# Weights in device memory: one contiguous block per transfer, or one long row per partition

## The chip, the cores and the metric

The kernel runs on all 8 cores of one Trainium2 chip. The metric is the device time in microseconds of the slowest core. The profile shows one execution of the program, taken on the slowest of its cores (core 1), and the trace holds all eight.

## What is computed

One layer of a streaming encoder on x of shape (1, 256, 2048) in float32: an RMS norm, one combined projection, an mLSTM head group beside a differential attention head group, an output projection, and then a SwiGLU. Cut to what matters:

```python
h = rms_norm(x, norm1_w)
p = h @ w_in                                  # (2048, 6152)
y_m = mlstm(p[mLSTM columns]); y_a = diff_attention(p[attention columns])
x = x + concat(y_m, y_a) @ w_out              # (2048, 2048)
h = rms_norm(x, norm2_w)
x = x + (silu(h @ w_gate) * (h @ w_up)) @ w_down   # 2048 -> 5632 -> 2048
```

Only 256 tokens pass through these matrices, so nearly every byte that a core reads is a weight that it uses once.

## The kernel before

The eight cores work on four chunks of 64 tokens, two cores (a "side" each) to a chunk. No core talks to another. Each reads its own copy of nearly the whole set of weights, and writes 128x512 elements of the output.

The weights of one side are laid out by the host (`_stream`) as 348 blocks of 128 partitions x 1024 floats, in the order of use. Two blocks make a group: 128 partitions x 8,192 B = 1 MB. On the core, groups lie in a ring of 15 slots (`ring`) and four spare slots (`spare`, memory that the first stages need for something else), 19 MB in all.

`plan()` (L117) fixes at build time which groups travel together. It gives a list `TRANSFERS`, in order of use: 52 transfers of one group and 61 of two neighbouring groups (2 MB, 16,384 B on each partition). The last two single groups are loaded in smaller pieces from another tensor (`single`), so 50 of one group and 61 of two come from the tensors in question. For each transfer the plan holds its slot, the group whose use frees that slot (`after`), and `place`, its running number among the transfers of its size.

The host function `packed(count)` (L1167) writes all transfers of one size into one tensor: `weights` for one group, `wide` for two. Each transfer is one block there, `[place, partition, row]`, with the 128 rows of a transfer one behind another without a gap, and transfer after transfer. The transfers of either kind therefore are each a contiguous 1 MB or 2 MB of memory.

On the core SyncE issues all of them, in the order of the plan. `load()` (L299) waits until `group_used` says that the slot is free (`sp.wait_ge`), and then issues one DMA for the whole transfer (L304). TensorE adds to `group_used` when it has used a group. The start (L316 to L324) puts the four pieces of x between the first eight groups; group 0 comes as two DMAs of 4,096 B on each partition (L319, L320). All these DMAs have one queue, and nothing but SyncE's own waits stands between them. The TensorE waits for a group by the semaphore of its slot, at the first matmul that reads it (`landed(g)`).

From about 125 us on the transfers are almost all of 2 MB. From about 245 us on the kernel is in the SwiGLU, where matmuls of L385 read the ring.

Of the kernel before, what the change touches and what calls it, by code (L numbers as in the profile page):

```python
# [28 lines left out]
P = 128  # L29
# [18 lines left out]
CH = 2 * NG  # L48
# [7 lines left out]
LATE = 6  # L56
G_FIRST = 4
SPARE = 4


C_MQ, C_MK, C_MV, C_MO, C_IF = 0, 512, 1024, 2048, 3072
# [20 lines left out]
def used_after(block):  # L82

    return block // 2
# [5 lines left out]
def plan():  # L90


    bases = {1: list(range(RING + SPARE)), 2: list(range(0, RING - 1, 2)) + list(range(RING, RING + SPARE, 2))}
    freed = [-1] * RING + [(used_after(B_MO) - 1, used_after(B_MV))[n // 2] for n in range(SPARE)]
    uses, place, out, g = [0] * (RING + SPARE), {1: 0, 2: 0}, [], 0
    while g < GROUPS_W:
# [66 lines left out]
def block_kernel(nc, x_win, consts, weights, wide, single, out):  # L163
    ctx = ExitStack()
    with ctx:
        def sb(name, shape, parts=P, dt=F32, stack=ctx):
            return stack.enter_context(nc.sbuf_tensor(name, [parts] + shape, dt))
# [9 lines left out]
        s = Signals(*[ctx.enter_context(nc.semaphore(n)) for n in SIGNALS])  # L177
        x_landed = [ctx.enter_context(nc.semaphore(f"x_landed{b}")) for b in range(4)]
        w_landed = [ctx.enter_context(nc.semaphore(f"w_landed{r}")) for r in range(RING + SPARE)]

# [8 lines left out]
        first.close()  # L189
        spare = sb("spare", [SPARE, 2, CH])  # L190

# [95 lines left out]
        def slots(n, count):  # L287

            return ring[:, n:n + count] if n < RING else spare[:, n - RING:n - RING + count]

        def slot(g):

            return slots(AT[g].slot + g - AT[g].group, 1)[:, 0]

        def landed(g):

            return w_landed[AT[g].slot], 16 * (AT[g].uses + 1)

        def load(sp, t):  # L299

            if t.after >= 0:
                sp.wait_ge(s.group_used, t.after + 1)
            source = {1: weights, 2: wide}[t.count][t.place]
            sp.dma_start(slots(t.slot, t.count), source.rearrange("p (g b n) -> p g b n", g=t.count, b=2)).then_inc(w_landed[t.slot], 16)  # L304

        def x_block(t, k):
# [6 lines left out]
        @block.sync  # L313
        def _(sp):

            for b in range(XB):  # L316
                sp.dma_start(xn[:, b], x_win[b]).then_inc(x_landed[b], 16)
                if b == 0:
                    sp.dma_start(slot(0)[:, 0], weights[0, :, 0:CH]).then_inc(s.first_landed, 16)  # L319
                    sp.dma_start(slot(0)[:, 1], weights[0, :, CH:2 * CH]).then_inc(landed(0)[0], 16)  # L320
                for g in range(max(1, X_GROUPS * b), X_GROUPS * (b + 1)):
                    load(sp, AT[g])
                if b == 1:
                    sp.dma_start(par[:, R_PAD:], consts[:, R_PAD:]).then_inc(s.late_landed, 16)  # L324
            for t in TRANSFERS:
                if 4 * X_GROUPS <= t.group < SINGLE // 2:
                    load(sp, t)
            for n in range(SINGLE, BLOCKS - 1):
                if n % 2 == 0:
                    sp.wait_ge(s.group_used, AT[n // 2].after + 1)  # L330
                sp.dma_start(slot(n // 2)[:, n % 2], single[n - SINGLE]).then_inc(single_landed[n - SINGLE], 16)
            for j in range(2):

                c = slice(NG * j, NG * (j + 1))
                sp.dma_start(slot(GROUPS_W - 1)[:, 1, c], single[3 + j, :, 0:NG]).then_inc(single_landed[3 + j], 16)
            for j in range(2):
                cols = slice(FS * j, FS * (j + 1))
                sp.wait_ge(s.out_ready, j + 1)
                sp.dma_start(out[:, cols], result[:, cols]).then_inc(s.out_stored, 16)
            sp.wait_ge(s.out_stored, 32)  # L340
# [803 lines left out]
def _tiles(w, rows=None):  # L1144

    t = w.reshape(-1, P, w.shape[1])
    return t if rows is None else t[rows]


def _stream(a, side):  # L1150


    w_in = np.roll(a["w_in"], -CH * side, axis=0)

    def cols(c, n):
        return _tiles(w_in[:, c:c + n])

    mqk = np.concatenate([cols(C_MK, NG), cols(C_MQ, NG)], axis=2)
    aqk = np.stack([cols(C_AK, CH).reshape(-1, 2, P, CH), cols(C_AQ, CH).reshape(-1, 2, P, CH)], axis=1).reshape(-1, P, CH)
    own_first = np.roll(a["w_out"], -CH * side, axis=1)  # L1160
    w_out = _tiles(own_first, OUT_ROWS).reshape(KT, P, 2, CH).transpose(0, 2, 1, 3).reshape(-1, P, CH)
    ff = [_tiles(np.roll(a[n], -CH * side, axis=0), FF_ROWS).reshape(KT, P, 2, SLICES, FS) for n in ("w_gate", "w_up")]
    ff = np.stack(ff, axis=4).transpose(3, 0, 1, 2, 4, 5).reshape(-1, P, CH)
    down = _tiles(a["w_down"][:, CH * side:CH * (side + 1)], DOWN_ROWS)
    blocks = np.concatenate([aqk, mqk, cols(C_MO, CH), cols(C_AV, CH), w_out[:KT - LATE], cols(C_MV, CH),
                             w_out[KT - LATE:], ff, down])
    def packed(count):  # L1167

        part = [blocks[2 * t.group:2 * (t.group + count)].transpose(1, 0, 2).reshape(P, -1) for t in TRANSFERS
                if t.count == count and t.group < SINGLE // 2]  # L1170
        return np.stack(part)

    single = np.zeros((5, P, CH), blocks.dtype)
    single[:3] = blocks[SINGLE:-1]
    single[3:, :, :NG] = blocks[-1].reshape(P, 2, 2, FS).transpose(2, 0, 1, 3).reshape(2, P, NG)
    return packed(1), packed(2), single
# [46 lines left out]
```

## Time and profile before

| | us |
|---|---|
| time before, median of 2 runs | 567.89 (566.93 to 568.84) |
| the profiled execution | 566.7 |
| its span on core 1, the slowest | 564.8 |
| spans of the eight cores | 562.0 to 564.8 |
| TensorE busy | 470.7 (83% of the span) |
| VectorE / ScalarE busy | 91.1 / 91.5 |
| DMA queue of SyncE: bytes, share of the 16 DMA engines' time | 185.02 MB, 97.7% |

The span runs from the first to the last instruction of a core; the time of the execution is 1.9 us longer than the longest span, and the median of the runs 1.2 us above this execution. A share of a DMA queue is the time that its packets took, as a part of what 16 DMA engines have in the span.

### The profile page before, as it was taken

How to read it: one execution, taken by the hardware profiler on the slowest of the kernel's cores; microseconds unless marked ns; L12 is line 12 of the kernel's file. 1: busy time of each engine (PE TensorE's matmuls, PEld its weight loads, DVE VectorE, ACT ScalarE, POOL GpSimd, SP SyncE). 2: the span in 40 equal slices, each digit the busy share in tenths (PEclk: the TensorE clock that was granted, in tenths of full speed). 3: DMA queues.
4: the chain of work that ended last, by engine and by line, in shares of the span. 5: the costliest groups of instructions: out<-in, count | busy, mean ns of one | idle time of the engine just before them, and what ended most of it. 6: DMA issues, size and time to landing. Idle time of an engine off the chain costs nothing.

```text
span 564.8 us, 5172 instructions; the slowest of 8 cores (562.0 to 564.8 us)
## 1 busy us (share of the span) xinstructions
PE 470.7 (83%) x2240; PEld 223.4 (40%) x2240; DVE 91.1 (16%) x205; ACT 91.5 (16%) x179; POOL 4.4 (1%) x18
## 2 busy tenths in 40 slices
PE   5999999999999999796677666668767878768696
PEld 5667669974865653231122121112212222212121
DVE  3354437384031001100000000000000000000001
ACT  3365354343515210200000000000000000000000
POOL 3000000000000000000000000000000000000000
PEclk9999999999999999898898998889787777887879
DMA  8999999999999999999999999999999999999993
GB/s 243 328 336 328 334 331 336 336 331 328 335 349 319 334 342 338 339 327 336 342 338 342 334 347 334 340 331 343 336 335 341 342 335 341 339 343 336 338 315 128
DMA packets 18023, 185.40 MB, mean 328 GB/s; under 512 B 2128, under 2 KB 2512, under 8 KB 3920
## 3 DMA queue, kind: packets, MB, share of 16 engines
q1 hardware_dynamic: 17856, 185.02, 97.7%
q8 instruction: 18, 0.29, 0.2%
q10 hardware_dynamic: 144, 0.05, 0.0%
q14 instruction: 5, 0.04, 0.0%
HBM read 184.80 MB, written 0.26 MB: 328 GB/s over the span
## 4 chain that ended last, share of the span: by engine, by line
PE 67%; DMA 19%; another core or an unknown queue 10%; DVE 1%; ACT 1%; SPq 1%; issue 1%; DVEq 0%
PE bank L385 40%; DMA ring<-wide 8%; DMA ring<-single 7%; PE bank L502 5%; PE bank L514 5%; DMA ring<-weights 4%; PE bank L458 2%; PE bank L426 2%; PE bank L429 2%; PE bank L430 2%; PE bank L412 2%; PE bank L392 1%; PE bank L414 1%; PE bank L415 1%
## 5 line engine op out<-in xcount | busy, mean ns | idle before, releaser
L385 PE MATMUL bank<-ring,work 128*64 128x512 f32 x692 | 185.5, 683 | 51.3 <-DMA ring<-wide 50.8
L385 PEld LDWEIGHTS bank<-ring,work 128*64 128x64 f32 x692 | 51.5, 153 | 177.8 <-issue 97.5
L385 PE MATMUL bank<-spare,work 128*64 128x512 f32 x184 | 58.8, 790 | 28.4 <-DMA spare<-wide 26.5
L840 ACT ACTIVATE work<-bank 128x256 f32<-128x256 f32 x11 | 4.2, 385 | 262.0 <-PE bank L385 262.0
L385 PEld LDWEIGHTS bank<-spare,work 128*64 128x64 f32 x184 | 15.3, 174 | 67.8 <-issue 32.5
L895 DVE TENSOR_TENSOR w_lo<-ring,w_hi 128x1024 fp32r<-128x1024 f32 (+1 forms) x32 | 30.4, 955 | 38.9 <-ACT w_hi L706 38.8
L1131 DVE TENSOR_TENSOR work<-work,bank 128x256 f32<-128x256 f32 x11 | 4.6, 421 | 174.6 <-ACT work L840 174.6
L706 ACT ACTIVATE w_hi<-ring 128x1024 fp32r<-128x1024 f32 (+1 forms) x32 | 26.4, 842 | 30.7 <-PE bank L430 18.5
L385 PE MATMUL bank<-ring,taps 128*64 128x512 f32 x128 | 29.7, 600 | 0.0
L426 PE MATMUL bank<-w_hi,ht_hi 128*128 128x512 f32 x64 | 26.1, 408 | 3.4 <-DVE w_lo L895 3.4
L502 PE MATMUL bank<-pt,xn 128*128 128x256 f32 x128 | 28.7, 382 | 0.0
L514 PE MATMUL bank<-ring,work 128*64 128x256 f32 x240 | 26.7, 380 | 0.0
L502 PEld LDWEIGHTS bank<-pt,xn 128*128 128x128 f32 x128 | 24.0, 190 | 5.9 <-issue 2.8
L429 PE MATMUL bank<-w_hi,ht_lo 128*128 128x512 f32 x64 | 25.1, 392 | 0.0
L430 PE MATMUL bank<-w_lo,ht_hi 128*128 128x512 f32 x64 | 25.0, 391 | 0.0
L385 PE MATMUL bank<-ring,heads 128*64 128x512 f32 x96 | 21.3, 593 | 0.0
L514 PEld LDWEIGHTS bank<-ring,work 128*64 128x64 f32 x240 | 17.0, 137 | 9.1 <-issue 0.8
L1124 DVE COPY work<-bank 128x256 f32<-128x256 f32 x11 | 4.7, 424 | 95.5 <-PE bank L392 95.5
L412 PE MATMUL bank<-ht_hi,w_hi 128*128 128x256 f32 x64 | 19.4, 304 | 0.1
L415 PE MATMUL bank<-ht_hi,w_lo 128*128 128x256 f32 x64 | 18.1, 282 | 0.0
L414 PE MATMUL bank<-ht_lo,w_hi 128*128 128x256 f32 x64 | 18.1, 282 | 0.0
L800 ACT ACTIVATE work<-bank,par 128x256 f32<-128x256 f32 x32 | 13.4, 471 | 27.2 <-PE bank L502 27.2
(194 smaller groups left out, 311.1 us busy)
## 6 DMA issues: line engine op xcount, KB each, us to landing
ring<-wide SPq DMA_DIRECT2D x48, 2048.0 KB, 54.2
ring<-weights SPq DMA_DIRECT2D x47, 1024.0 KB, 31.3
spare<-wide SPq DMA_DIRECT2D x13, 2048.0 KB, 52.7
xn<-x_win SPq DMA_DIRECT2D x4, 512.0 KB, 14.8
spare<-weights SPq DMA_DIRECT2D x2, 1024.0 KB, 49.3
ring<-single SPq DMA_DIRECT2D x3, 512.0 KB, 42.1
ring<-weights SPq DMA_DIRECT2D x2, 512.0 KB, 8.2
ring<-single SPq DMA_DIRECT2D x2, 256.0 KB, 33.6
```

Of the source, the lines that this page charges most:

```text
L385: mm = pe.matmul(dst[halves[h], :], lhs, w[:, NG * h:NG * (h + 1)], start=first, stop=last, skip_group_check=True)
L412: pe.matmul(dst, w_hi[:, c], ht_hi[:, k, :], start=k == 0 and b % 2 == 0, stop=False, skip_group_check=True)
L414: pe.matmul(dst, w_hi[:, c], ht_lo[:, k, :], start=False, stop=False, skip_group_check=True)
L415: mm = pe.matmul(dst, w_lo[:, c], ht_hi[:, k, :], start=False, stop=k == KT - 1, skip_group_check=True)
L426: mm = pe.matmul(dst[:], ht_hi[:, k, own_t], w_hi[:, c], start=k == 0, stop=False)
L429: pe.matmul(dst[:], ht_lo[:, k, own_t], w_hi[:, c], start=False, stop=False)
L430: mm = pe.matmul(dst[:], ht_hi[:, k, own_t], w_lo[:, c], start=False, stop=k == KT - 1)
L502: mm = pe.matmul(bank[2 + i % 2][:, SEQ * j:SEQ * (j + 1)], x_block(t, k), pt[:, t, SEQ * kind:SEQ * (kind + 1)], start=j == 0 and t == 0, ...
L514: mm = pe.matmul(dst[halves[h], DV * j:DV * (j + 1)], gs[kind][:, k, o:o + T], w[:, NG * h + DV * j:NG * h + DV * (j + 1)], start=k == 0 a ...
L706: act.activation(w_hi[:, at:at + cols], slot(g)[:, block % 2, 0:cols], ACT.Copy).then_inc(s.hi_done, 1)
L800: a = act.activation(gs[kind][:, k, :], bank[2 + i % 2][:, SEQ * j:SEQ * (j + 1)], ACT.Copy, scale=par[:, R_N1 + k:R_N1 + k + 1])
L895: dve.tensor_tensor(w_lo[:, at:at + cols], slot(block // 2)[:, block % 2, 0:cols], w_hi[:, at:at + cols].bitcast(F32), ALU.subtract).then_ ...
```

## The change

Each of the two tensors becomes an array of 128 rows, one per partition. A row holds that partition's pieces of all transfers of the size, one behind another, and 1,024 floats (4,096 B) of zeros at its end. A transfer is now a slice of columns: 128 pieces of 8,192 B or 16,384 B, whose starts lie one pitch apart. The pitch of `weights` goes from 8,192 B to 50 x 8,192 + 4,096 = 413,696 B, that of `wide` from 16,384 B to 61 x 16,384 + 4,096 = 1,003,520 B. Nothing else is changed: neither the plan, the order, the sizes, the waits, the slots nor the instructions that compute.

```diff
+PITCH = 1024
@@ load()
-            source = {1: weights, 2: wide}[t.count][t.place]
+            row = 2 * CH * t.count
+            source = {1: weights, 2: wide}[t.count][:, row * t.place:row * (t.place + 1)]
             sp.dma_start(slots(t.slot, t.count), source.rearrange("p (g b n) -> p g b n", g=t.count, b=2)).then_inc(w_landed[t.slot], 16)
@@ SyncE, first block
-                    sp.dma_start(slot(0)[:, 0], weights[0, :, 0:CH]).then_inc(s.first_landed, 16)
-                    sp.dma_start(slot(0)[:, 1], weights[0, :, CH:2 * CH]).then_inc(landed(0)[0], 16)
+                    sp.dma_start(slot(0)[:, 0], weights[:, 0:CH]).then_inc(s.first_landed, 16)
+                    sp.dma_start(slot(0)[:, 1], weights[:, CH:2 * CH]).then_inc(landed(0)[0], 16)
@@ packed(count)
         part = [blocks[2 * t.group:2 * (t.group + count)].transpose(1, 0, 2).reshape(P, -1) for t in TRANSFERS
                 if t.count == count and t.group < SINGLE // 2]
-        return np.stack(part)
+        return np.concatenate(part + [np.zeros((P, PITCH), blocks.dtype)], axis=1)
```

## Rows read from the trace of the kernel before

**Rows 1.** Spans and granted TensorE clock of the cores (part of the list).
```profile
core 0: 562.8 us, clock 0.902
core 1: 564.8 us, clock 0.903
...
core 7: 562.0 us, clock 0.923
```

**Rows 2.** The page, DMA by 40 equal slices of 14.1 us: busy share, GB/s, packets.
```profile
DMA  8999999999999999999999999999999999999993
GB/s 243 328 336 328 334 331 336 336 331 328 335 349 319 334 342 338 339 327 336 342 338 342 334 347 334 340 331 343 336 335 341 342 335 341 339 343 336 338 315 128
...
q1 hardware_dynamic: 17856, 185.02, 97.7%
```

**Rows 3.** Core 1 by stretches: length, busy and instructions per engine, PEclk, DMA share, GB/s.
```profile
40.00:110.00 70.00, 69.94 (x443) 56.82 (x442) 34.65 (x67) 30.41 (x48) 0.00 (x0) 1.00 1.00 333
125.00:240.00 115.00, 111.21 (x644) 62.02 (x640) 18.65 (x57) 33.14 (x70) 0.00 (x0) 0.99 1.00 335
245.00:520.00 275.00, 203.71 (x738) 57.12 (x736) 9.30 (x22) 4.23 (x11) 0.00 (x0) 0.84 1.00 339
520.00:562.00 42.00, 33.73 (x128) 9.00 (x124) 0.94 (x2) 0.00 (x0) 0.00 (x0) 0.82 0.81 275
```

**Rows 4.** The chain that ended last, in order of time: start us, us, what.
```profile
194.82 13.99 PE bank L514 x128
...
244.15 47.54 DMA ring<-wide
...
522.39 37.46 DMA ring<-single
```

**Rows 5.** Waits of SyncE: line, whom it waited for, us in total, times, longest us.
```profile
SPq L304 <- PE bank L385: 294.3, 67, 12.9
SPq L304 <- PE bank L514: 45.5, 8, 19.7
```

**Rows 6.** Issues of L304 between 158 and 159 us: duration ns, start, time to landing.
```profile
L304 SPq DMA_DIRECT2D ring<-wide x1: 328/328/328, 158.3 to 158.3; - x1
...
DMA to landing us min/median/max: 13.8/13.8/13.8
```

**Rows 7.** DMA issues on the page: count, KB each, median us from issue to landing.
```profile
ring<-wide SPq DMA_DIRECT2D x48, 2048.0 KB, 54.2
ring<-weights SPq DMA_DIRECT2D x47, 1024.0 KB, 31.3
spare<-wide SPq DMA_DIRECT2D x13, 2048.0 KB, 52.7
...
spare<-weights SPq DMA_DIRECT2D x2, 1024.0 KB, 49.3
...
ring<-weights SPq DMA_DIRECT2D x2, 512.0 KB, 8.2
```

**Rows 8.** DMA of core 1, 40 to 100 us: packets, MB, share (1 MB transfers only).
```profile
q1 hardware_dynamic: 2731, 19.89, 100.0%
```

**Rows 9.** The same, core 1, 300 to 400 us (nearly all 2 MB transfers).
```profile
q1 hardware_dynamic: 2463, 33.78, 100.0%
```

**Rows 10.** The same on core 0, 300 to 400 us.
```profile
q1 hardware_dynamic: 2459, 33.72, 100.0%
```

**Rows 11.** DMA of core 1, 3 to 9 us, 40 slices of 0.15 us; then q1.
```profile
DMA  9999977999999940000069999970249954679999
GB/s 361 383 413 377 372 264 251 328 109 137 109 191 82 55 27 0 0 0 0 27 109 164 191 191 191 164 55 27 82 137 191 164 219 191 246 328 382 437 437 410
...
q1 hardware_dynamic: 310, 1.14, 92.7%
```

**Rows 12.** GB/s of core 1 in 40 slices of 0.6 us, 135 to 160 us.
```profile
GB/s 249 341 419 315 341 236 393 393 288 315 393 393 367 262 367 393 315 315 288 367 419 367 236 288 341 341 301 354 354 315 315 315 380 393 288 328 341 380 341 315
```

## The prediction

> **What bounds the kernel now.** I read the spans of the cores first, then the DMA lines of the page, then the stretches, and last the chain and SyncE's waits. The eight cores end within 2.8 us of each other [rows 1], so there is no single late core, and core 1 can stand for all. The page shows TensorE busy for 83% of the span, which alone would point there. The DMA lines say otherwise: the 16 DMA engines are at 9 tenths or more in every slice but the first and the last, at 315 to 349 GB/s [rows 2]. A transfer is under way from the first microsecond to the last weight. In the stretches one sees two regimes. Until about 240 us TensorE is busy all the time (69.94 of 70, 111.21 of 115) and the DMA engines are too; from 245 to 520 us TensorE has 203.71 of 275 us, the DMA engines still 1.00 [rows 3]. The chain agrees: before 244 us it runs through matmuls, then jumps to a transfer of 47.54 us, later to one of 37.46 us that begins at 522.39 and leads into the end [rows 4]. So the end is set by the bytes and their rate.
>
> SyncE does wait, for long sums [rows 5], but these waits cost something only where the DMA queue runs dry. It comes nearest to that at 158.3 us: the 2 MB issued then land after 13.8 us [rows 6], of which their own bytes take 2.097 MB / 335 GB/s = 6.3 us (rate from [rows 3]). Some 7.5 us of older work stood in the queue. After 245 us the median time to landing is above 50 us [rows 7]: the queue is full with all that the ring can hold. So TensorE never starves the DMA queue now, and a microsecond lost in the transfers is lost at the end, wherever it falls. A microsecond gained is gained too, up to 7.5 us before 158 us.
>
> **The change, part by part.**
>
> The instructions. The 49 whole transfers of one group, the 61 of two and the two halves of group 0 [rows 7] stay as many DMAs, in the same order, behind the same waits; an issue takes 328 ns on SyncE as before [rows 6], beside 6 us of transfer. Nothing is moved past a queue, no wait is added, and the compute engines get the same work: 0 us.
>
> The packets. A partition's piece is contiguous before and after, 8,192 B or 16,384 B. The 2,731 packets between 40 and 100 us carry 19.89 MB, which is 7.3 KB each, the small ones that end a DMA among them [rows 8]; so a packet is a whole piece, and there is no run across two partitions that the change could break. 49 x 128 + 61 x 128 = 14,080 packets stay 14,080, or 880 for each of 16 DMA engines. Bytes read: 50 x 1.049 + 61 x 2.097 = 180.4 MB as before; the 4,096 B at a row's end are never read: 0 us.
>
> The addresses. This alone is new. Where a DMA engine found its next piece 8 or 16 KB further on, it now finds it 413,696 or 1,003,520 B further on. What a start at a distant place costs, or what it saves if neighbouring places got in each other's way, the trace of before does not show directly, since all its large transfers are contiguous. So I bound it from both sides, first with the base. By q1's bytes the 1 MB transfers run at 19.89 / 60 = 331.5 GB/s [rows 8] and the 2 MB ones at 33.78 / 100 = 337.8 GB/s [rows 9]. The 180.4 MB thus take 52.4 / 331.5 + 127.9 / 337.8 = 158.2 + 378.7 = 536.9 us of the 564.8; what is left is x, the constants, the start and the tail.
>
> A lower bound. The best slice of the page moved 349 GB/s for 14 us [rows 2]. If the new addresses let every slice be like it, the weights take 180.4 / 349 = 516.8 us, 20.1 us less. Until 158 us the gain would be 5.8 us, under the 7.5 us of lead, so nothing is given back to TensorE. Slices of 0.6 us reach 419 GB/s [rows 12], so the DMA engines themselves can go faster and are held up for moments. By what, the rows can't say. It may be the total demand of cores that read from one memory (cores 0 and 1 both move 33.7 to 33.8 MB in the same 100 us [rows 9, 10]), which new addresses do not lessen, or pieces that meet in one part of the memory, which they might.
>
> An upper bound, by two rows. Near: the cost of a start. A piece of 8,192 B takes 8,192 x 16 / 331.5 = 395.4 ns on its DMA engine, one of 16,384 B 776.1 ns; two of the first are 14.7 ns longer than one of the second. That is what one more start costs where the next piece adjoins. If the jump costs the same once more, it is 880 x 14.7 ns = 12.9 us. Far: the pieces of group 0 are the only large ones with gaps between them (4,096 B at a pitch of 8,192 B). They run in the first microseconds, where q1's 310 packets took 16 x 6 x 0.927 us / 310 = 287 ns each [rows 11], against 4,096 x 16 / 331.5 = 198 ns. 89 ns on each of 880 would be 78 us, a time near 646 us. I don't take this row as a price: it holds a pause of 0.6 us with next to no transfer at all, constants and pieces of x, and a start-up of eight cores at once.
>
> I take 0. The measured case nearest to a steady stream is the middle of the kernel. There the 16 DMA engines of each core already read at many places at a time, in pieces of at most 16 KB. Doubling the length of a piece (and with it the distance between the DMA engines' places) changed the rate by 1.9% (331.5 to 337.8), so the addresses have little hold on it; the near bound is the most that this row supports.
>
> A rule speaks against a gain. The Trainium skill, page "HBM Reference", section "Specifications (TRN2)", gives each core about 358 GB/s of the memory that it shares with one neighbour. By that the two cores are at 94% of the whole now, and even a perfect layout would make the weights 180.4 / 358 = 503.9 us, an end that no slice here shows. A second rule bears on the pad: page "DMA: Bandwidth & Descriptors", section "Latency and other measured facts", says that row pitches at large powers of two slow copies down, and that a pad of 4 KiB or contiguous tiles bring the full rate. The new pitches are 101 x 4,096 and 245 x 4,096 B, the old tiles contiguous, so by it both kernels run at full rate and the sum changes by 0; no run so far shows a pitch of either kind.
>
> The sum: 564.8 + 0 + 0 + 0 = 564.8 us of span, 566.7 us for that execution, and 567.9 us beside the median, which is 1.2 us above it.
>
> **The rivals.**
>
> *The jump costs time (slower).* Mechanism: every piece begins in a part of the memory that the DMA engine did not just read, so the first bytes come later, and the 880 pieces of each DMA engine add up, since that queue is never empty. For it: the start of a piece already costs 14.7 ns; nothing hides it, as the DMA engines are at 1.00. Against it: several pieces are in the memory's hands at once, and each piece lasts 395 or 776 ns, long beside a late first byte. With one start's price more, 564.8 + 12.9 + 1.9 + 1.2 = 581 us. It decides from 2% of 567.9, 11.4 us, which is 12.9 ns per piece.
>
> *The spread helps (faster).* Mechanism: before, the 16 DMA engines of a core all read within one block of 1 or 2 MB, at distances that are powers of two; if they often meet in one part of the memory, the pad and the long pitches part them. For it: moments at 419 beside moments at 236 GB/s [rows 12]. Against it: the mean is the same within 1 GB/s on cores 0 and 1 [rows 9, 10], and steady over long stretches (335 and 339 in 115 and 275 us) [rows 3], which looks like a limit, not like luck. At the best slice's rate it gives 564.8 - 20.1 + 1.9 + 1.2 = 548 us. It decides from 11.4 us, that is from 180.4 / 525.5 = 343 GB/s for all weights.
>
> *The pieces are cut (the change doesn't do what it says; slower).* If a source with gaps made the DMA break pieces into halves, 880 further starts at 14.7 ns at least give 581 us again. The existing halves of group 0, with gaps, are single pieces, so this has little chance.
>
> **How the numbers follow.** The forecast, no change within 2%, gets 0.60: both bounds are reached only if the addresses matter more than any steady row shows. Its own range is 560 to 577 us. The jump gets 0.18 and the cut 0.02, the spread 0.20. A difference under 2% is about what a measurement of this kernel can't tell from none. So faster 0.20, same 0.60, slower 0.20. The range reaches from the faster case, somewhat short of its 548, to just past the slower case's 581: 552 to 584 us; outside it I leave 0.08 below and 0.10 above, the last for the far bound.
>
> **What would show each step right or wrong.** Packets of q1 should be 17,856 within a few; more means a cut. The 2 MB stretch (300 to 400 us) should move 33.8 MB; 33.2 MB or less is the jump, 34.3 or more the spread. If the jump costs a fixed price per piece, the 1 MB stretch (40 to 100 us) must lose about twice as large a part as the 2 MB one (14.7 of 395 against 14.7 of 776 ns); an equal part in both speaks for a memory that gives less altogether. The time to landing at 158 us says how much lead is left: if the transfers get faster by over 7.5 us by then, it falls to 6 us and the rest of that gain is lost to TensorE. The prediction is wrong if the rate of these stretches changes by over 2%, and its reasoning is wrong if the rate changes and the end does not follow.

## The result, and the profile after

The changed kernel takes 566.16 us in the median against 567.82 us: ratio 0.9963, 95% interval 0.9949 to 0.9977. That is some 2 us less, far under 2%, but clear of no change. The medians are over all runs and the ratios over the fast ones alone, since in some executions of either kernel the cores of one die show a lower granted clock and end some 3% later.

Spans and granted clock of the cores in the profiled execution of the changed kernel, which answer to [rows 1]:

```profile
core 0: 560.6 us, clock 0.904
core 1: 561.5 us, clock 0.917
...
core 7: 564.5 us, clock 0.946
```

The slowest core is now core 7. Its page, DMA by 40 slices and q1, as [rows 2]:

```profile
DMA  7999999999999999999999999999999999999995
GB/s 222 326 338 331 338 330 336 335 336 334 334 333 340 331 333 333 334 327 334 355 331 339 336 330 324 334 339 330 346 326 337 341 334 333 339 334 341 345 332 185
...
q1 hardware_dynamic: 17856, 185.02, 97.6%
```

The 17,856 packets and 185.02 MB are the same to the digit: no piece is cut. The last two slices moved 332 and 185 GB/s; before they were 315 and 128 [rows 2], though on core 1. The stretches of core 7, columns as in [rows 3]:

```profile
40.00:110.00 70.00, 69.93 (x440) 56.70 (x439) 34.92 (x67) 29.91 (x49) 0.00 (x0) 1.00 0.99 335
125.00:240.00 115.00, 111.21 (x644) 62.18 (x642) 19.33 (x58) 33.78 (x72) 0.00 (x0) 0.99 1.00 334
245.00:520.00 275.00, 191.45 (x740) 55.62 (x738) 9.30 (x22) 4.22 (x11) 0.00 (x0) 0.90 0.99 336
520.00:562.00 42.00, 30.77 (x128) 8.40 (x124) 1.27 (x3) 0.00 (x0) 0.00 (x0) 0.95 0.88 301
```

The long stretches are no faster (335, 334, 336 against 333, 335, 339); the last 42 us are (301 against 275 GB/s, DMA share 0.88 against 0.81). That sets core 7 beside core 1. Over all eight cores the mean from 250 to 500 us went from 338.9 to 337.8 GB/s, and that of the last 42 us from 275 to 285. So on this chip the gain is at the end. The stretch from 540 to 562 us in slices of 0.55 us shows it. First the kernel before, core 1:

```profile
DMA  7999698999998999998987767553321111110000
GB/s 268 357 298 372 253 432 298 328 313 246 283 238 328 313 272 324 324 365 220 313 298 283 294 257 305 231 223 156 138 86 74 45 56 56 45 56 22 19 0 0
```

and the changed kernel, core 1 as well (540 to 562 us):

```profile
DMA  8989999999999899997999988865331000018400
GB/s 283 387 298 372 372 402 313 372 298 357 343 305 298 290 395 313 320 343 261 372 387 253 272 313 324 313 272 201 123 123 45 19 0 0 0 35 274 168 0 0
```

Read the digits from the left. Before, the share falls to 1 tenth and stays there for six slices, 3.3 us, at some 50 GB/s. At 339 GB/s for 16 DMA engines, or 21 GB/s each, that is two or three that still work off their part, while the rest have nothing left to do. In the changed kernel that plateau is gone on core 1 (the digits 1, 8, 4 near the end are the output's stores). It is not gone on every core. Core 7, the slowest of the changed kernel, still has four slices at 1 and 2 tenths, and this execution ends only 0.4 us before that of the kernel before (566.3 against 566.7 us):

```profile
DMA  9899799999698999999998999999885421120000
GB/s 417 313 357 402 268 343 328 357 343 387 238 387 298 357 357 387 261 283 290 320 380 313 328 410 331 302 302 276 268 339 216 190 86 56 48 78 30 4 0 0
```

The trace has one more thing to say on this. The queue's 124 DMAs end in 1,984 packets of 4 B, which is 16 each, and each DMA raises its semaphore 16 times; I take one for each DMA engine that has done its share. The time from the first to the sixteenth, which I call the spread, tells how far apart the DMA engines are. Its median per core over the transfers that landed from 440 to 520 us was 5.8 to 11.0 us before (mean 8.8) and 3.3 to 5.9 us after (mean 4.6). It builds up along the kernel: for the transfers that landed from 20 to 80 us it is 2.7 us before and 2.0 after, for those from 500 to 560 us 9.5 and 5.1 (means of eight cores). A group can be used only when the last engine is done, and the last weights wait for the one that lags most.

### The profile page after: what moved, and what is told of

Read it like the earlier page. It is cut to its first block, busy times and chain, and to the rows that moved or that the text cites. A ratio compares the mean times of both kernels' runs of the same rounds, so it can differ in the third digit from the quotient of the medians.

```text
span 564.5 us, 5172 instructions; the slowest of 8 cores (559.8 to 564.5 us)
## 1 busy us (share of the span) xinstructions
PE 455.3 (81%) x2240; PEld 221.7 (39%) x2240; DVE 91.1 (16%) x205; ACT 91.3 (16%) x179; POOL 4.4 (1%) x18
## 3 DMA queue, kind: packets, MB, share of 16 engines
q1 hardware_dynamic: 17856, 185.02, 97.6%
## 4 chain that ended last, share of the span: by engine, by line
PE 65%; DMA 19%; another core or an unknown queue 12%; DVE 1%; ACT 1%; SPq 1%; issue 1%; DVEq 0%
PE bank L387 39%; DMA ring<-wide 9%; DMA ring<-single 7%; PE bank L504 5%; PE bank L516 5%; DMA ring<-weights 4%; PE bank L460 2%; PE bank L428 2%; PE bank L431 2%; PE bank L432 2%; PE bank L414 2%; PE bank L416 1%; PE bank L417 1%; PE bank L394 1%
## 5 line engine op out<-in xcount | busy, mean ns | idle before, releaser
L387 PE MATMUL bank<-ring,work 128*64 128x512 f32 x692 | 176.0, 653 | 66.2 <-DMA ring<-wide 63.9
L387 PEld LDWEIGHTS bank<-ring,work 128*64 128x64 f32 x692 | 50.2, 148 | 184.8 <-issue 91.4
L387 PE MATMUL bank<-spare,work 128*64 128x512 f32 x184 | 52.8, 720 | 28.4 <-DMA spare<-wide 25.3
L516 PEld LDWEIGHTS bank<-ring,work 128*64 128x64 f32 x240 | 17.0, 137 | 9.1 <-issue 0.8
```

Of the source, the lines that this page charges most:

```text
L387: mm = pe.matmul(dst[halves[h], :], lhs, w[:, NG * h:NG * (h + 1)], start=first, stop=last, skip_group_check=True)
L516: mm = pe.matmul(dst[halves[h], DV * j:DV * (j + 1)], gs[kind][:, k, o:o + T], w[:, NG * h + DV * j:NG * h + DV * (j + 1)], start=k == 0 a ...
```

## The experiments

Each is timed against the kernel before on its own chip (561 to 563 us there), and the ratio is to that. Experiments 1 to 4 ran on a second chip, 5 to 8 on a third, 9 to 12 on a fourth and 13 to 16 on a fifth. "Spread" is the mean over the eight cores, for transfers that landed from 440 to 520 us. The unchanged kernel, timed again as experiments 5 and 15, came out at 1.0025 and 1.0014, so a difference of 0.2% between two programs means nothing.

**1. Is it the pad?** `PITCH = 0` in the changed kernel.

> The changed kernel with nothing added to the pitch: 409,600 and 999,424 B instead of 413,696 and 1,003,520 B. Theory evenness: the gain of 1.7 us (567.8 to 566.2) comes from the last microseconds, where fewer and fewer of the 16 DMA engines still work. A partition's pieces no longer lie at one and the same place modulo 1 or 2 MB in every transfer, so no DMA engine is slow all the time. The pad has no part in that: ratio to before 0.996 as with the pad, DMA share in the last 42 us above 0.82. Theory pad (pieces of several DMA engines met in one part of the memory, and the 4,096 B part them): ratio 1.00 or above.

Measured 0.9938 (0.9916 to 0.9960), spread 3.1 us. The pad is not what gains.

**2. Contiguous blocks with a gap.** Each transfer stays one block; `GAP = 9` rows follow it.

```diff
+            source = {1: weights, 2: wide}[t.count][t.place, 0:P * row]
...
+        return np.concatenate([blocks_flat, np.zeros((len(part), GAP * 2 * CH * count), blocks.dtype)], axis=1)
```

> The kernel before, every transfer still one contiguous block of 1 or 2 MB, but 9 rows (9 x 8,192 or 9 x 16,384 B) left empty behind each block. Theory evenness: this alone makes a partition's place modulo 1 or 2 MB move from transfer to transfer, so the DMA engines end closer together as in the changed kernel: ratio 0.996, full rate until later in the last 22 us. Theory distance (long distances between the pieces of one transfer matter): ratio 1.000, as before.

Measured 0.9972 (0.9949 to 0.9994), spread 4.4 us. At first sight this was evenness by moving places.

**3. Pitches of powers of two.** `PITCH = {1: 14 * 2048, 2: 3 * 4096}` floats.

> The changed kernel with pitches of powers of two: 64 x 8,192 = 524,288 B and 64 x 16,384 = 1,048,576 B. Now all 128 pieces of one transfer lie at the same place modulo 512 KB or 1 MB, though that place moves from transfer to transfer. Theory evenness alone: all DMA engines are treated alike, ratio 0.996. Theory meeting pieces (the memory has parts that the pieces of one transfer then share): the rate in the middle falls, ratio above 1.02; by the Trainium skill, page DMA: Bandwidth & Descriptors, section Latency and other measured facts, copies at a pitch of 512 KiB ran at 207 of 214 GB/s and at 2 MiB at 164, which by itself would be 3% and more.

Measured 694 us in the profiled execution against 563, 23% slower; the six executions lie between 691 and 731 us, with a median of 715, 27% slower. DMA of core 7, 300 to 400 us, to be held against [rows 9]:

```profile
DMA  9899789899978899899999999999999999999999
GB/s 288 275 249 301 236 275 269 275 269 295 282 275 311 301 262 269 242 256 275 249 262 229 262 269 236 262 256 242 262 262 262 236 288 249 256 249 262 269 249 265
...
q1 hardware_dynamic: 1890, 26.44, 96.0%
```

26.44 MB where 33.78 moved before (on core 1 of the first chip): the DMA engines are nearly as busy (96.0% against 100.0%), with 22% fewer bytes. Over all eight cores and against experiment 1 on the same chip, the loss is 25% from 40 to 110 us, at the pitch of 524,288 B (252.8 against 335.5 GB/s), and 19% from 250 to 500 us, at 1,048,576 B (277.4 against 344.4). By the Trainium skill, page "DMA: Bandwidth & Descriptors", section "Latency and other measured facts", row pitches at large powers of two slow copies between tensors in device memory. The trace agrees in direction, but its loss at 524,288 B, 25%, is far above the page's 207 of 214 GB/s at 512 KiB, and the measurement decides.

**4. Only the 2 MB transfers by partition.**

```diff
+            source = weights[t.place] if t.count == 1 else wide[:, row * t.place:row * (t.place + 1)]
```

> Only the 2 MB transfers (127.9 of 180.4 MB) are laid out by partition, with the pad; the 1 MB ones stay contiguous blocks. Theory evenness: the lag between DMA engines that counts at the end is what has built up since, mostly in the 2 MB stage, so most of the gain is there: ratio 0.996 to 0.998. If the 1 MB stage carries the gain: ratio 1.000.

Measured 0.9938 (0.9919 to 0.9957), spread 3.4 us, the ratio of experiment 1 on the same chip: the whole gain is there without the 1 MB transfers.

**5 to 8. One chip for both kernels.** The kernel before, the changed kernel, the changed one with `PITCH = 0`, and experiment 2 with `GAP = 128`.

> The kernel before once more, unchanged, so that its trace and those of the next three come from one chip. Ratio to before 1.000, with an interval of some 0.2% to each side. Theory evenness: the spread between the first and the last of the 16 DMA engines to finish one transfer grows along the kernel, to 8 to 10 us in the last 80 us, as in the first trace; the DMA engines' busy time summed over 16 is about the same as in the other layouts.

> The changed kernel once more, on the chip of the three others. Theory evenness: ratio 0.994 to 0.997, spread at the end 3 to 5 us.

> The changed kernel without the 4,096 B, beside the one with them on the same chip. If the pad costs something at these pitches, this one is faster than the changed kernel by up to 0.3% (0.9938 against 0.9963 on two different chips); if that was the chip, both have the same ratio.

> As the experiment with a gap of 9 rows behind each contiguous block, but with 128 rows: blocks start 2 MB and 4 MB apart instead of 1 MB and 2 MB. A gap again, but a partition's pieces now stay at the same place modulo 2 and 4 MB in every transfer. Theory evenness by moving places: no gain, ratio 1.000, spread at the end 8 to 10 us as in the kernel before. Rival, that any distance between transfers helps: 0.997 and a spread of 3 to 5 us as with 9 rows.

Measured 1.0025 (0.9997 to 1.0052), 0.9928 (0.9907 to 0.9949), 0.9933 (0.9912 to 0.9955) and 0.9975 (0.9955 to 0.9994). With and without the pad the changed kernel is the same. Cores of the kernel before, this time:

```profile
core 0: 561.8 us, clock 0.869
core 1: 559.5 us, clock 0.877
core 2: 553.5 us, clock 0.913
```

and of the changed one:

```profile
core 0: 552.8 us, clock 0.890
core 1: 553.9 us, clock 0.896
core 2: 553.1 us, clock 0.909
```

The kernel before loses most on core 0 (9.0 us), whose spread was 13.9 us, and least on core 2 (0.4 us, spread 6.5). Its profiled execution, 563.6 us, was the longest of the six that its ratio rests on (from 559.0 us), so the two traces lie 7.8 us apart where the ratios say 4. DMA of core 0 in slices of 0.625 us from 535 us on, before:

```profile
DMA  8999998799998999998776443321111112100000
GB/s 301 380 406 380 328 328 295 288 393 341 347 367 347 331 344 344 295 305 298 285 279 272 190 180 134 125 92 79 59 52 52 52 52 72 49 10 0 0 0 20
```

and changed:

```profile
DMA  9999999998999997764221000380000000000000
GB/s 406 354 354 328 354 367 288 374 334 308 321 341 308 344 256 292 308 262 187 115 79 39 0 0 0 129 277 13 0 0 0 0 0 0 0 0 0 0 0 0
```

Before, the way down from under 8 tenths to nothing takes 16 slices, 10 us, after 7 slices, some 4 us. Core 0 ran at 341 GB/s from 250 to 500 us in the kernel before and at 343 in the changed one. Here the mean of the eight cores rose too, from 342.3 to 343.8 GB/s, while from 40 to 110 us it fell from 338.3 to 334.9. That fall is the price of a jump: a piece of 8,192 B takes 131,072 / 334.9 = 391.4 ns instead of 387.4, so 4 ns for each of the 392 such pieces of a DMA engine, 1.6 us. The packets show where it lies. The pieces themselves take 387 ns in the mean in both kernels; what is new is idle time between them, a DMA share of 0.99 instead of 1.00. On the first chip the share fell alike (0.999 to 0.991), but the pieces got 2 ns shorter, and the rate stayed (334.0 and 333.8 GB/s).

The gap of 128 rows broke the theory of moving places: no place moved modulo 2 MB, yet the ratio fell, and the spread was 5.5 us, not 8 to 10.

**9 to 12. The pad at a power of two, and what shifts.** `PITCH = {1: 14 * 2048 + 1024, 2: 3 * 4096 + 1024}`; experiments 2 and 8 again; and zeros only ahead of the first block:

```diff
+            at = AHEAD * 2 * CH * t.count + size * t.place
+            source = {1: weights, 2: wide}[t.count][at:at + size]
```

> The layout with pitches of 524,288 and 1,048,576 B, which ran at 270 GB/s instead of 337 and took 27% longer, with the 4,096 B of the change added to each pitch. Theory meeting pieces: the 4,096 B part the pieces of one transfer, the full rate comes back, ratio 0.993 to 0.998 as for the change. Rival, that long pitches of this size are slow with or without a pad: ratio above 1.1.

> Contiguous blocks with 9 empty rows behind each, once more, beside the same with 128 rows and with rows only ahead. Theory moving places: ratio 0.997 or less, spread between first and last DMA engine near the end 4 to 5 us (4.4 as the mean over cores at the first time).

> Contiguous blocks with 128 empty rows behind each, once more: 0.9975 and a mean spread of 5.5 us at the first time, where moving places had predicted 1.000 and 8 to 10. If the distance between transfers counts and not whether the places move modulo a power of two, both come back so; if the first value was chance: 1.000 and 8 us or more.

> The kernel before with contiguous blocks right behind one another, but 9 rows (72 KB and 144 KB) of zeros ahead of the first block of each tensor, so that all places are shifted and none moves. If what counts is that a DMA engine's places change from transfer to transfer in a new way: no effect, ratio 1.000, spread 8 to 10 us. Rival, that the tensors' starts (against each other or against the neighbour core's) were unlucky: ratio 0.997 and a spread of 4 to 6 us.

Measured 0.9921 (0.9892 to 0.9949), 0.9949 (0.9929 to 0.9969), 0.9970 (0.9950 to 0.9990) and 0.9957 (0.9934 to 0.9980). The gap of 128 rows gains again, if little, with a spread of 7.0 us. The first, core 2, 300 to 400 us, to be held against core 7 in experiment 3:

```profile
q1 hardware_dynamic: 2499, 34.36, 99.7%
```

So 4,096 B bring back the full rate (34.36 MB where 26.44 had moved; over eight cores 343.3 GB/s from 250 to 500 us where it was 277.4). That is what the pad is good for, and the pitches of the change don't need it. The last one says that a shift of the start alone gains some 0.4% (spread 5.4 us).

**13 to 16. Which shift?** Rows of zeros behind the last block alone (the first line), or ahead of the first and behind the last so that each tensor grows by a whole block (the second); then the kernel before and experiment 12 again.

```diff
+AHEAD, BEHIND = 0, 9
...
+AHEAD, BEHIND = 9, 119
```

> The kernel before with 9 rows of zeros behind the last block of each tensor. Inside a tensor all stays where it was; only the tensors laid out after it in memory (the other one, and those of a neighbour core) start elsewhere. Theory start of tensors against each other: ratio 0.996, spread near the end 4 to 6 us. Theory own place: ratio 1.000, spread 8 to 10 us.

> 9 rows of zeros ahead of the first block and 119 behind the last, in each tensor, so that its length grows by a whole block of 1 or 2 MB and the starts of all tensors against each other stay the same modulo that. Only the place of each piece against such a boundary is shifted. Theory own place: ratio 0.996, spread 4 to 6 us. Theory start of tensors against each other: ratio 1.000, spread 8 to 10 us.

> The kernel before, unchanged, a third trace. If its spread is a property of the layout: 8 to 10 us again (8.8 and 9.2 so far) and ratio 1.000. If it is chance from execution to execution: it may be 4 to 6 us, as in the shifted ones.

> The kernel before with 9 rows of zeros ahead in each tensor, once more. If shifting the start alone brings the gain: ratio 0.994 to 0.998 and a spread of 4.5 to 6.5 us, as at the first time (0.9957 and 5.4).

Measured 0.9958 (0.9938 to 0.9978), 0.9957 (0.9937 to 0.9977), 1.0014 (0.9993 to 1.0035) and 0.9976 (0.9956 to 0.9995). Both theories had one of the first two at 1.000, and neither was; and the kernel before itself had a spread of only 6.3 us in this execution. So neither the start of tensors against each other nor the place of a piece modulo a block is the cause by itself. Both theories also take for granted how the tensors lie in memory, and no trace shows an address.

The profiled executions together, but for that of experiment 3. "this run" is the time of the execution, "GB/s" the rate from 250 to 500 us. "sd" is the standard deviation, in ns, of the time of one piece of 16,384 B in the same stretch. "spread" is that near the end, "4 MB left" the time at which all but the last 4 MB of weights had come, "last" the end of the last piece of weights, and "way down" what lies between. All but the time are means over eight cores, and sd, spread and the last three are worked out from the packets' and semaphores' times in the traces:

```
                        chip  ratio   this run  GB/s   sd   spread  4 MB left  last   way down
before                  1     1       566.7     338.9  216  8.8     540.9      557.3  16.4
changed                 1     0.9963  566.3     337.8  196  4.6     541.7      556.0  14.3
changed, no pad         2     0.9938  559.5     344.4  178  3.1     535.9      549.6  13.7
only 2 MB by partition  2     0.9938  558.5     344.0  187  3.4     535.8      549.0  13.2
blocks, 9 rows gap      2     0.9972  560.8     342.9  229  4.4     537.5      551.2  13.7
before again            3     1.0025  563.6     342.3  212  9.2     535.7      551.9  16.2
changed again           3     0.9928  555.8     343.8  184  3.6     533.2      546.9  13.7
changed, no pad, again  3     0.9933  556.0     344.4  179  3.7     532.6      546.6  14.0
blocks, 128 rows gap    3     0.9975  557.2     342.5  216  5.5     535.1      549.2  14.2
powers of two with pad  4     0.9921  556.2     343.3  188  4.2     534.3      548.0  13.7
blocks, 9 rows again    4     0.9949  558.1     342.8  225  5.2     535.0      549.2  14.2
blocks, 128 rows again  4     0.9970  558.6     343.1  212  7.0     535.3      550.3  14.9
rows ahead only         4     0.9957  558.4     343.1  214  5.4     534.6      549.1  14.4
before, third           5     1.0014  558.5     342.8  212  6.3     534.9      550.0  15.1
rows ahead only, again  5     0.9976  558.4     343.3  214  4.9     533.7      547.9  14.2
rows behind only        5     0.9958  558.8     342.8  218  6.3     534.7      549.7  15.0
rows ahead and behind   5     0.9957  557.9     343.5  217  5.9     534.5      549.1  14.6
```

Laid out by partition, the spread is 3.1 to 4.6 us in six executions. In blocks it is 4.4 to 9.2 us in eleven, and the unchanged kernel has the three of 8.8, 9.2 and 6.3. On the third and the fourth chip the time of an execution follows its spread from the largest to the smallest; on the fifth, where the times differ by 0.9 us, it does not. The way down gets shorter with the spread, from 16 to 14 us.

Two effects seem to add up. In every block layout, shifted or not, the time of one piece varies by 212 to 229 ns; laid out by partition it varies by 178 to 196 ns, so the long hold-ups get milder, and a shift of blocks has no part in that. Yet a shift narrows the spread too. The ratios go the same way on the second to the fourth chip: 0.995 to 0.998 for shifted blocks, 0.992 to 0.994 for rows by partition. On the third chip the changed kernel has its last 4 MB to go some 2.5 us earlier than the kernel before, and wins another 2.5 us in them. On the first chip it wins only in them, 2.1 us, and is 0.8 us late until then. No variant is shown to beat the changed kernel: the five at 0.992 to 0.994 lie within each other's intervals.

## Why the prediction was wrong

*The forecast.* No change, 567.9 us, was meant as nothing that can be measured. The time of 566.16 lies inside the range and inside the case's own 560 to 577, which are wide beside what came. But the ratio's interval ends at 0.9977, so there is a gain, some 2 us on the first chip and 4 us (0.7%) on the third. That a difference under 2% can't be told from none was wrong too: the interval is 0.14% to each side.

*What held.* The bound: the bytes and their rate. The instructions, packets and bytes did not change (17,856, 185.02 MB). The lead at 158 us all but stayed: one 2 MB issue at 159.0 us on core 7 landed after 12.5 us, against 13.8 on core 1 [rows 6]. The middle ran within 1% of its old rate, so "the addresses have little hold on it" was right for the rate, at these pitches. Core 7 moved 20.04 MB from 40 to 100 us and 33.33 MB from 300 to 400 us, beside 19.89 and 33.78 MB of core 1 [rows 8, 9], and reached the sign of neither rival. The statement was too wide, though: at pitches of powers of two they have a hold of 19 to 25%.

*The step that failed* is the one that set up the sum: "what is left is x, the constants, the start and the tail", taken as the same before and after. The tail was a term of the addresses. The sum divided all bytes by a rate of 16 DMA engines together, but the end belongs to the one that lags most. The last digit [rows 2] and the 0.81 of the last stretch [rows 3] pointed there. The packets give a way down of 16.4 us, where 4 MB at 339 GB/s need 12; the prediction set no price on that, and named no sign for an end that moves while the rate stays. The changed kernel takes 2.1 us less there, on the first chip more than the whole of the gain in the last landing (557.3 to 556.0 us). On the third chip that is half of it. The other half came earlier, so the zero that the prediction put on the stream was off there too, if by little: 342.3 to 343.8 GB/s from 250 to 500 us.

*The rivals.* The jump does cost, but some 4 ns per piece, not the 12.9 ns at which it would have decided. The DMA share from 250 to 500 us, the mean of eight cores, fell from 1.00 to 0.994 on the first chip and 0.995 on the third, which is 4 to 5 ns of 776; in return the pieces got 2 ns shorter on the first chip (772 to 770) and 8 ns on the third (765 to 757). The near bound's 14.7 ns mixes in such hold-ups: the quickest 5% of the pieces of the kernel before take at most 309 and 611 ns on every core, and by these one more start costs 2 x 309 - 611 = 7 ns. The far bound of 89 ns falls, as far as one row of a start-up can say: from 3 to 9 us core 7 now takes 16 x 6 x 0.883 / 368 = 230 ns for a packet, less than the 287 from [rows 11], although the pieces of group 0 now lie 413,696 B apart:

```profile
q1 hardware_dynamic: 368, 1.38, 88.3%
```

The rival of the faster case (*the spread helps*) named pieces that get in each other's way, which the milder hold-ups fit but do not prove, and the wrong quantity. It priced a higher common rate, 349 GB/s where 337.8 ran, 3% more; the rate of the 2 MB stage went down by 0.3% on the first chip and up by 0.4% on the third. It did not price the evenness among the DMA engines. The cut did not happen.

*A sum.* The 5.8 us that the lower bound gives until 158 us come to some 7 us by the prediction's own rates (1 MB transfers to about 125 us, 2 MB ones behind). That is still under the 7.5 us of lead, and nothing hangs on it.

*What stays open.* That by-partition layouts keep the DMA engines closer together, and make the long hold-ups of a piece milder, is what the traces show; why is not settled. Three causes were put to the test, and each failed in its plain form: places that move modulo 2 MB (the gap of 128 rows), the tensors' starts against each other (rows ahead and behind gained as well), the place of a piece against a boundary (rows behind gained as well). The unchanged layout in 50 and 61 exact blocks is a little worse than every other one but that of experiment 3, and its spread varies from one execution to the next (8.8, 9.2, 6.3 us). That the lag causes the whole time lost is argued from where the time goes, not shown: no run makes one DMA engine late and leaves the rest.

## What to carry to other kernels

Where a kernel is bound by one long stream, look at how it ends: the DMA share in fine slices of the last 20 us shows whether the DMA engines finish together, and the mean rate in the middle does not. Keep row pitches away from powers of two such as the 524,288 and 1,048,576 B of experiment 3, or add 4,096 B. At the other pitches tried here, rows far apart read as fast as contiguous blocks within 1%, with pieces of 8 or 16 KB. An average that is the same can still hide a late engine, so price the tail as a term of its own.

## What the runs showed of the hardware

Four things I had not expected. Pitches of 524,288 and 1,048,576 B cost 25% and 19% of the rate over eight cores, and 4,096 B more on each give it back (277.4, then 343.3 GB/s from 250 to 500 us, on two chips).

At these pitches the DMA engines also ran far apart: the spread near the end was 25.8 us in the mean, from 7.2 on one core to 40.9 on another. The cores went in pairs there. From 40 to 110 us cores 0 to 7 ran at 263, 262, 237, 237, 246, 248, 263 and 266 GB/s, and cores 0 and 1 had the spreads of 40.6 and 40.9 us.

The DMA engines of a core drift apart along the stream, in the kernel before on the first chip from 2.7 us to 9.5 us.

And a piece is either quick or held up. In the kernel before, 65% of the pieces of 8,192 B between 40 and 110 us took 315 ns or less, the mean being 390. Of the pieces of 16,384 B from 250 to 500 us, 44% took 620 ns or less and 15% over 1,000, the mean being 772. At 309 ns each, 16 DMA engines would move 424 GB/s, an estimate from these times; what they moved in the mean was 334 and 339.
